# HGRN2 output weights: the low part written by ScalarE and an accumulating DMA instead of VectorE

## The chip, the cores and the metric

The kernel runs on one core of one Trainium2 chip. The metric is the device time of one execution in microseconds; the time before is the median of three runs, 319.05 us (318.77 to 319.17). A profile of one execution goes with it, and the trace that it was made from.

## The reference

Two layers work on a sequence of 256 tokens with 1024 features. The first is native sparse attention, the second HGRN2, a gated linear recurrence. Each layer is

```
x <- x + W_out( mixer(RMSNorm(x)) * silu(z) )
```

and a last RMSNorm closes the trunk. For HGRN2 (`hgrn2_mixer`) the end of the layer is: `o` from the recurrence, divided by its root mean square per head, times `g_norm`, times `silu(z)`, and then the product with `hg_w_out`, a 1024 x 1024 matrix in float32. All inputs and outputs are float32.

## The kernel before

**Splitting.** TensorE takes its operands as fp32r, a rounded float32. To keep accuracy every weight and every activation is split in two: a high part, the value rounded to fp32r, and a low part, the raw value minus the high part. A product is then three matmuls: high weights with high activations, high with low, low with high. ScalarE writes the high part of a weight (`w_hi`, L865, a copy with rounding), VectorE subtracts it from the raw weight and writes the low part (`w_lo`, L1105). Activations go the same way: ScalarE writes `h_hi` (L908), VectorE `h_lo` (L1236).

**Units.** All weights are cut into 19 units of 1024 rows and 512 columns, 2 MB each. Units 0 to 8 belong to the first layer, 9 to 18 to the second; the last two, V_O0 and V_O1, are the left and right half of HGRN2's output matrix, V_Z0 and V_Z1 ahead of them the halves of its gate. Raw weights alternate between two buffers `raw_0` and `raw_1`, split ones between two slots of `w_hi` and `w_lo`. A unit is split in four quarters of two row blocks, 128 x 1024 elements or 512 KB each. After V_O1 no unit follows, so its raw buffer and that of V_O0 are not loaded again.

**Order.** TensorE's work is one list, `SCHEDULE`, written out by hand as strings of letters (`ORDER`, `H_ORDER`, L81 and L83). ScalarE, VectorE and GpSimd each walk through the same list and do, after the step that fills a bank, what that step asks of them. All are in-order queues. `SPREAD` and `LAG` (L225, L229) give, for each quarter, the place in this list at which ScalarE rounds it and VectorE subtracts it. For V_O0 ScalarE's places are: quarter 0 after the step that computes `o` for the first token tile and first head half, quarters 1 and 2 behind the first piece of the second V_Z1 product, quarter 3 after the second cross step. All four quarters of V_O1 stand behind the first piece of V_O0's first product.

**The end of the list.** In order: the second `z` product of V_Z1 into bank 3; the transposes `yT` of the first token tile (banks 4 and 5); `o` of the second token tile, first head half into bank 2, second into bank 3; V_O0 for the first token tile, in four pieces of two row blocks (six matmuls each), with `yT` of the second tile after the third piece; V_O1 for the first tile, three pieces; then V_O0 and V_O1 for the second tile, interleaved, with the fourth piece of V_O1's first tile after two pieces of V_O0's. A bank can be written again when its reader has emptied it: bank 3 by the SiLU of ScalarE (L995) that writes `z_hg`. Before a V_O product of a tile TensorE waits until both halves of its transposed y are split. In `parts` (L591) it waits, for each row block, until the quarter's low part is there (`lo_done`, one count for all units).

**GpSimd** multiplies `z_hg` by the norm's weights (L1551) and issues three loads of a row broadcast to 128 partitions, the last of them `final_norm` (L1554).

Of the kernel before, what the change touches and what calls it, by code (L numbers as in the profile page):

```python
# [33 lines left out]
NQ = 4  # L34
# [7 lines left out]
ALU = mybir.AluOpType  # L42
ACT = mybir.ActivationFunctionType
# [9 lines left out]
V_V0, V_V1, V_F0, V_Q0, V_F1, V_Q1, V_Z0, V_Z1, V_O0, V_O1 = range(9, 19)  # L53
NRAW = 2
# [165 lines left out]
def split_count(u, kk):  # L220

    return kk + 1 if u == 0 else KT + NQ * (u - 1) + kk // 2 + 1


SPREAD = {U_KW: (0, 0, 3, 2), U_Q0: (7, 6, 29, 0), U_Q1: (0, 59, 13, 61), U_Z0: (0, 0, 4, 2), U_Z1: (3, 8, 5, 0), U_O0: (22, 18, 7, 37), U_O1: (44, 82, 83, 135), V_V0: (0, 2, 2, 2), V_V1: (0, 0, 26, 21), V_F0: (0, 0, 41, 5), V_Q0: (11, 3, 19, 73), V_F1: (0, 0, 6, 2), V_Q1: (3, 2, 26, 12), V_Z0: (1, 6, 2, 0), V_Z1: (2, 0, 14, 49), V_O0: (1, 3, 2, 5), V_O1: (5, 0, 2, 3)}  # L225
GATED_LAG = 6
CMP_LAG = 3
GATED_AT = [max(LAST[("pv", job)], LAST[Z_GROUPS[-1]] + job) for job in range(4)]
LAG = {U_O0: 1, U_O1: 5, V_Z0: 4, U_Z0: 1, U_Q1: 10, V_O1: 2, V_Q0: 8, V_F1: 3, V_Z1: 4, V_F0: 8, V_V1: 2, U_Z1: 4, U_KW: 2, U_Q0: 2, V_V0: 1, V_O0: 2, V_Q1: 4}  # L229
SPLIT_HI_AT, SPLIT_LO_AT = split_places()  # L230


def program(nc, t_in, out):
    with ExitStack() as ctx:
# [6 lines left out]
        raw = [raw_0[:, :, 0:UW], raw_1[:]]  # L241
        wg = raw_0[:, :, UW:UW + GW]
        w_hi = sb("w_hi", [P, 2, KT, UW], FR)
        w_lo = sb("w_lo", [P, 2, KT, UW], FR)
# [91 lines left out]
        def sem(name):  # L336
            return ctx.enter_context(nc.semaphore(name))
# [14 lines left out]
        g_in = [sem(f"g_in{i}") for i in range(4)]  # L352
        hi_done = sem("hi_done")
        lo_done = sem("lo_done")
        ident_zero = sem("ident_zero")
        ident_in = sem("ident_in")
        pv_done = sem("pv_done")
# [147 lines left out]
        def split_parts(u, q):  # L505


            if u not in (U_Z0, U_Z1):
                sl = slice(2 * q, 2 * q + 2)
                return [(w_hi[:, u % 2, sl], raw[u % NRAW][:, sl], w_lo[:, u % 2, sl])]  # L510
            tile = lambda w, kk: w[:, u % 2, kk].rearrange("p (r g d) -> p r g d", r=R, d=HD)
            return [(tile(w_hi, kk), raw[u % NRAW][:, kk].rearrange("p (g r d) -> p r g d", r=R, d=HD), tile(w_lo, kk))
                    for kk in (2 * q, 2 * q + 1)]
# [73 lines left out]
        def _(pe):  # L587
# [2 lines left out]

            def parts(u, kk):  # L591

                pe.wait_ge(lo_done, split_count(u, kk))

            def act_ready(L, t, u):

# [9 lines left out]
            for n, (step, banks) in enumerate(SCHEDULE):  # L606
# [15 lines left out]
                if kind == "hT":  # L622
                    _, L, t, q = step
# [5 lines left out]
                    src = x[:, t] if L == 0 else xn_1 if t == 0 else y_hg[:, t]  # L629
                    per_bank = 4 if L else 2  # L630
                    for j in range(per_bank):
                        c = (per_bank * q + j) * P
                        m = nc.tensor.transpose(ps[:, j * P:(j + 1) * P], src[:, c:c + P], ident[:])  # L633
                elif kind == "gc":
                    pe.wait_ge(ident_in, 1)
                    pe.wait_ge(g_cols_in, 16)
                    m = nc.tensor.transpose(ps[:, 0:KT], g_rows[0:KT], ident[0:KT, 0:KT])
                elif kind == "rs":
                    pe.wait_ge(ones_set, 1)
                    pe.wait_ge(diag_set, TT)  # L640
                    for t in range(TT):
                        m = mm(ps[:, t * P:(t + 1) * P], ones, diag[:, t], t == 0, t == 1)
                elif kind == "pa" and step[1] == 0:

                    _, u, t, sl = step
                    kk = sl
# [4 lines left out]
                    for low in ("h", "w") if t == 0 else ("w", "h"):  # L651
                        if low == "h":
                            wait_taken(pe, ("hT", 0, t, kk // 2))
                            m = mm(ps[:], h_lo[:, kk, t * P:(t + 1) * P], w_hi[:, u, kk], False, t == 1 and kk == KT - 1)
                        else:
                            parts(u, kk)
                            m = mm(ps[:], hi, w_lo[:, u, kk], False, t == 0 and kk == KT - 1)
                elif kind == "pa":

                    _, u, t, sl = step  # L660
# [5 lines left out]
                    for kk in (2 * sl, 2 * sl + 1):  # L666
# [4 lines left out]
                        m = mm(ps[:], h_lo[:, kk, t * P:(t + 1) * P], w_hi[:, u % 2, kk], False, kk == KT - 1)  # L671
# [146 lines left out]
                elif kind == "o":  # L818
                    _, c, hh = step
# [34 lines left out]
        def _(act):  # L854
            def split_hi(u, quarters=range(NQ)):

                if u >= 2:
                    wait_unit_used(act, u - 2)
                if u >= NRAW:
                    act.wait_ge(raw_in[u % NRAW], raw_count(u))  # L860
                for q in quarters:
                    if u == 1:
                        act.wait_ge(second_in[q // 2], 16)
                    for dst, src, _ in split_parts(u, q):
                        m = nc.scalar.activation(dst, src, ACT.Copy)  # L865
                    m.then_inc(hi_done, 1)

            def h0_hi_part(t, kk):
# [217 lines left out]
        def _(dve):  # L1086
# [13 lines left out]
            def split_lo(u, quarters=range(NQ)):  # L1100

                for q in quarters:
                    dve.wait_ge(hi_done, split_count(u, 2 * q))
                    for hi, src, lo in split_parts(u, q):
                        m = V.tensor_tensor(lo, src, hi.bitcast(F32), ALU.subtract)  # L1105
                    m.then_inc(lo_done, 1)
# [106 lines left out]
            for n, (step, _) in enumerate(SCHEDULE):  # L1213
# [275 lines left out]
                        dve.wait_ge(z_tanh, group + 1)  # L1489
                        V.scalar_tensor_tensor(z_rows(group), bk(zk)[:], 1.0, z_rows(group), ALU.add, ALU.mult).then_inc(taken(zk), 1)  # L1490
                for u, q in SPLIT_LO_AT.get(n, []):
                    split_lo(u, [q])


        @block.gpsimd
        def _(pool):
            GP = nc.gpsimd
            row = lambda ap: ap.unsqueeze(0).broadcast_to([P, D])
            GP.memset(one_cols[:], 1.0).then_inc(one_cols_set, 1)
            GP.memset(ident[:], 0.0).then_inc(ident_zero, 1)  # L1500
            pool.wait_ge(ident_zero, 1)
            GP.affine_select(ident[:], ident[:], [[-1, P]], ALU.not_equal, 1.0, base=0, channel_multiplier=1).then_inc(ident_in, 1)
            GP.memset(vc_hi[:].bitcast(F32), 0.0).then_inc(zeros, 1)
            GP.memset(vc_lo[:].bitcast(F32), 0.0).then_inc(zeros, 1)
            GP.memset(wg_two[:, :, GW:HD].bitcast(F32), 0.0).then_inc(wg_pad, 1)


            for n, (step, _) in enumerate(SCHEDULE):
                kind, key = step[0], bank_key(step)
                if LAST.get(key) == n:  # L1510
                    if kind == "pa" and step[1] in (U_KS, U_KW, U_Q0, U_Q1):
                        u, t = step[1], step[2]
                        j = STAGE.index((u, t))
                        is_k = u in (U_KS, U_KW)
                        w = (G if is_k else 8) * HD

                        if is_k:
                            pool.wait_ge(r_ab, j + 1)
                        else:
                            wait_taken(pool, key)  # L1520
                        if j >= 2:
                            wait_full(pool, ("stage", j - 2))
                        r = rp[:, 2 + j % 2]
                        if is_k:
                            twice = lambda ap: bc(ap.rearrange("p (g d) -> p g d", d=HD), 2, 2)
                            GP.tensor_tensor(r.rearrange("p (g u d) -> p g u d", u=2, d=HD), twice(rp[:, 0, 0:w]),
                                             twice(rp[:, 1, 0:w]), ALU.add).then_inc(r_sum, 1)
                        else:
                            GP.tensor_tensor(r, rp[:, 0], rp[:, 1], ALU.add).then_inc(r_sum, 1)
                    elif kind == "pt":  # L1530
                        it = step[1]
                        if it == 0:
                            for first in range(NS):
                                scale_item(pool, first)
                        if it + NS < NI:
                            scale_item(pool, it + NS)
                        if it + NS == NI - 1:
                            pool.wait_ge(z_scaled, 4)
                            pool.dma_start(g_row[:], row(t_in["norm_w"][1])).then_inc(g_in[2], 16)
                    elif step == ("lev", 0, 1, 1):  # L1540
                        for hh in range(2):
                            for c in range(TT):
                                wait_full(pool, ("lev", 0, hh, c))
                        GP.memset(attn[:, :, :, 0:HD], 0.0).then_inc(attn_zero, 1)
                    elif kind == "pa" and step[1] in (V_Z0, V_Z1):
                        u, t = step[1], step[2]
                        wait_taken(pool, key)
                        pool.wait_ge(g_in[1], 16)
                        pool.wait_ge(qk_up, 2 * LAST_LV)
                        zs = z_hg[:, t, (u - V_Z0) * UW:(u - V_Z0 + 1) * UW]  # L1550
                        GP.tensor_tensor(zs, zs, g_row[:, (u - V_Z0) * UW:(u - V_Z0 + 1) * UW], ALU.mult).then_inc(z_g, 1)  # L1551
                        if u == V_Z1 and t == 1:
                            pool.wait_ge(z_g, 4)
                            pool.dma_start(g_row[:], row(t_in["final_norm"])).then_inc(g_in[3], 16)  # L1554
                    if key == ("hT", 1, 1, 1):
                        wait_full(pool, key)
                        pool.wait_ge(normed, TT)
                        pool.dma_start(l_land, t_in["c_levels"]).then_inc(levels_in, 16)
                        pool.dma_start(g_row[:], row(t_in["hg_norm"])).then_inc(g_in[1], 16)


# [54 lines left out]
```

## Time and profile before

| what | us |
|---|---|
| timed runs, median (lowest to highest) | 319.05 (318.77 to 319.17) |
| span of the profiled execution, first to last instruction | 316.8 |
| median less span: what lies around the span | 2.25 |
| TensorE busy | 307.6 |
| VectorE busy | 240.4 |
| ScalarE busy | 183.8 |
| GpSimd busy | 47.0 |
| `w_lo` subtractions, 80 over the whole kernel | 86.8 |
| `w_hi` copies, 80 over the whole kernel | 72.6 |

The profile gives the execution's time as its span; no separate total of that one execution is listed, so the median of the timed runs stands beside it. Busy times are sums over the whole span; the engines run side by side, so they do not add up. A matmul counts as busy from its start to its modelled end, and one begins before the last has ended, so the distance between two starts (0.227 us for 512 columns at the end of the kernel) says more than the length of one (0.39 us).

### The profile page before, as it was taken

The numbers are of one execution on the slowest core, as the hardware profiler recorded it, in microseconds if no ns is written. First come the engines' busy times: TensorE is split into PE (matmuls) and PEld (weight loads), VectorE is DVE, ScalarE is ACT, GpSimd is POOL, SyncE is SP. The second block draws the span as 40 slices with busy tenths as digits, with TensorE's granted clock in tenths as the row PEclk, the third lists the DMA queues.
The fourth block names the chain that finished last, engine by engine and source line by source line (L and its number), as shares of the span: only waits on it lengthen the run. The fifth ranks groups of instructions, "written<-read, shape, count | busy, mean of one in ns | idle before, by whom it ended". The sixth has DMA issues, their size and how long they took to land.

```text
span 316.8 us, 5853 instructions
## 1 busy us (share of the span) xinstructions
PE 307.6 (97%) x2228; PEld 262.8 (83%) x2228; DVE 240.4 (76%) x423; ACT 183.8 (58%) x387; POOL 47.0 (15%) x51
## 2 busy tenths in 40 slices
PE   7999999999999999999999999999999989999993
PEld 5899788878899788877788889999997768888882
DVE  3969987899799878988748824477878997498941
ACT  4885262467794775866545744775264307897432
POOL 1003003031412341656000100000000100222000
PEclk9999999999999999999999999999999999999998
DMA  7999894756604800160270984374915233002011
GB/s 226 398 383 356 275 371 149 240 228 139 128 2 92 177 0 2 24 241 2 72 263 6 357 290 155 115 260 134 336 69 173 94 129 142 1 2 66 2 66 66
DMA packets 27819, 49.34 MB, mean 156 GB/s; under 512 B 2376, under 2 KB 6736, under 8 KB 27792
## 3 DMA queue, kind: packets, MB, share of 16 engines
q1 hardware_dynamic: 24896, 44.32, 43.0%
q10 hardware_dynamic: 2384, 2.63, 2.5%
q0 software_dynamic: 512, 2.03, 1.9%
q8 instruction: 18, 0.29, 0.4%
q14 instruction: 9, 0.07, 0.1%
HBM read 47.92 MB, written 1.05 MB: 155 GB/s over the span
## 4 chain that ended last, share of the span: by engine, by line
PE 78%; DVE 15%; issue 3%; DMA 2%; ACT 1%; SPq 0%; DVEq 0%; ACTq 0%
PE bank L589 73%; DVE w_lo L1105 3%; PE bank L768 2%; DVE nmax L1353 2%; DMA x_res<-in_x 2%; DVE qk L1164 1%; DVE prob_t L1365 1%; PE bank L633 1%; PE bank L691 1%; ACT prob L974 1%; DVE y_hg L1433 1%; DVE zT L1309 1%; PE bank L835 1%; DVE y_hg L1427 0%; DVE q L1280 0%
## 5 line engine op out<-in xcount | busy, mean ns | idle before, releaser
L1105 DVE TENSOR_TENSOR w_lo<-raw,w_hi 128x1024 fp32r<-128x1024 f32 (+1 forms) x80 | 86.8, 1138 | 19.3 <-ACT w_hi L865 19.3
L865 ACT ACTIVATE w_hi<-raw 128x1024 fp32r<-128x1024 f32 (+1 forms) x80 | 72.6, 966 | 15.7 <-PE bank L589 12.4
L589 PE MATMUL bank<-w_hi,h_hi 128*128 128x512 f32 x192 | 78.0, 406 | 0.0
L589 PE MATMUL bank<-w_hi,h_lo 128*128 128x512 f32 x192 | 75.1, 391 | 0.0
L589 PE MATMUL bank<-w_lo,h_hi 128*128 128x512 f32 x192 | 74.9, 390 | 0.0
L589 PE MATMUL bank<-h_hi,w_hi 128*128 128x256 f32 x224 | 64.7, 289 | 0.0
L589 PE MATMUL bank<-h_hi,w_lo 128*128 128x256 f32 x224 | 63.4, 283 | 0.0
L589 PE MATMUL bank<-h_lo,w_hi 128*128 128x256 f32 x224 | 63.4, 283 | 0.0
L589 PEld LDWEIGHTS bank<-h_lo,w_hi 128*128 128x128 f32 x224 | 42.9, 192 | 0.3
L589 PEld LDWEIGHTS bank<-h_hi,w_hi 128*128 128x128 f32 x224 | 43.0, 192 | 0.2
L589 PEld LDWEIGHTS bank<-h_hi,w_lo 128*128 128x128 f32 x224 | 42.9, 192 | 0.0
L589 PEld LDWEIGHTS bank<-w_hi,h_lo 128*128 128x128 f32 x192 | 36.0, 188 | 7.7
L589 PEld LDWEIGHTS bank<-w_hi,h_hi 128*128 128x128 f32 x192 | 36.2, 188 | 7.6 <-issue 1.0
L589 PEld LDWEIGHTS bank<-w_lo,h_hi 128*128 128x128 f32 x192 | 36.2, 188 | 6.5
L974 ACT ACTIVATE prob<-bank,nmax 128x128 f32<-128x128 f32 (+1 forms) x64 | 26.2, 421 | 15.3 <-DVE nmax L1353 12.2
L502 POOL TENSOR_TENSOR prob<-prob,scl 128x512 f32<-128x512 f32 x24 | 26.7, 1114 | 39.2 <-DVE scl L1136 19.8
L1164 DVE TENSOR_TENSOR qk<-qk,ft 128x1024 f32<-128x1024 f32 x12 | 14.5, 1229 | 4.9 <-PE bank L589 4.9
L1353 DVE TENSOR_REDUCE nmax<-bank 128x2 f32<-128x512 f32 (+1 forms) x24 | 16.4, 682 | 0.9 <-PE bank L589 0.8
L589 PEld LDWEIGHTS bank<-qk 128*64 128x64 f32 (+1 forms) x368 | 13.9, 140 | 3.7 <-issue 3.6
L589 PE MATMUL bank<-k,q 128*128 128x256 f32 x96 | 16.3, 296 | 0.0
L589 PE MATMUL bank<-qk 128*64 128x32 f32 (+2 forms) x368 | 14.7, 226 | 1.3 <-DVE qk L1164 1.3
L768 PE MATMUL bank<-ident,prob 128*128 128x128 f32 x96 | 14.2, 275 | 0.0
(207 smaller groups left out, 400.4 us busy)
## 6 DMA issues: line engine op xcount, KB each, us to landing
raw<-in_hg SPq DMA_DIRECT2D x16, 1024.0 KB, 7.0
raw<-in_nsa SPq DMA_DIRECT2D x10, 1024.0 KB, 7.6
raw<-in_nsa_out SPq DMA_DIRECT2D x8, 512.0 KB, 8.3
raw<-in_hg_out SPq DMA_DIRECT2D x4, 1024.0 KB, 6.2
raw<-in_nsa SPq DMA_DIRECT2D x2, 1120.0 KB, 7.4
raw<-in_nsa SPq DMA_DIRECT2D x8, 256.0 KB, 5.8
w<-in_w1k SPq DMA_DIRECT2D x2, 1024.0 KB, 12.8
w<-in_w1v ACTq DMA_DIRECT2D x2, 1024.0 KB, 6.8
```

Of the source, the lines that this page charges most:

```text
L502: nc.gpsimd.tensor_tensor(v(pb_), v(pb_), bc(scl[:, it, 0:nb], 512 // nb, 2), ALU.mult).then_inc(scaled, 1)
L589: return nc.tensor.matmul(o, lhsT, rhs, start=start, stop=stop, skip_group_check=True)
L633: m = nc.tensor.transpose(ps[:, j * P:(j + 1) * P], src[:, c:c + P], ident[:])
L691: m = nc.tensor.transpose(ps[:, c * P:(c + 1) * P], rp[:, 2 + j % 2, c * P:(c + 1) * P], ident[:])
L768: m = nc.tensor.transpose(ps[:, c * P:(c + 1) * P], probs[:, prob_slot(it), c * P:(c + 1) * P], ident[:])
L835: m = nc.tensor.transpose(ps[:, j * P:(j + 1) * P], y_hg[:, c, col:col + P], ident[:])
L865: m = nc.scalar.activation(dst, src, ACT.Copy)
L974: m = nc.scalar.activation(probs[:, prob_slot(it), c * w:(c + 1) * w], ps[:, c * w:(c + 1) * w], ACT.Exp, bias=nmax[:, it, c:c + 1], accum ...
L1105: m = V.tensor_tensor(lo, src, hi.bitcast(F32), ALU.subtract)
L1164: V.tensor_tensor(both, both, factor, ALU.mult).then_inc(qk_up, 1)
L1309: V.tensor_tensor(both(z_rows(Z_GROUPS.index(key))), both(ps[:]), bc(rs_row, 2, 1), ALU.mult).then_inc(z_scaled, 1)
L1353: V.tensor_reduce(nmax[:, it, 0:nb], ps[:].rearrange("p (a b) -> p a b", a=nb), AX.X, ALU.max, negate=True).then_inc(rowmax, 1)
```

## The change

For the two units V_O0 and V_O1 VectorE's subtraction is left out. Behind each rounded copy ScalarE writes the same raw values again, rounded and with the sign turned, into the place of the low part. GpSimd waits for that and issues a DMA that adds the raw values to it in SBUF. What then stands there is raw minus rounded. TensorE waits for the DMA's own semaphore, one for each quarter. The places in the list stay; the DMA's place is that of ScalarE's rounding.

```diff
+ADDED = (V_O0, V_O1)
...
+        lo_added = {(u, q): sem(f"lo_added{u}_{q}") for u in ADDED for q in range(NQ)}
...
             def parts(u, kk):
 
-                pe.wait_ge(lo_done, split_count(u, kk))
+                if u in ADDED:
+                    pe.wait_ge(lo_added[u, kk // 2], 16)
+                else:
+                    pe.wait_ge(lo_done, split_count(u, kk))
...
-                    for dst, src, _ in split_parts(u, q):
+                    for dst, src, low in split_parts(u, q):
                         m = nc.scalar.activation(dst, src, ACT.Copy)
+                        if u in ADDED:
+                            m = nc.scalar.activation(low, src, ACT.Copy, scale=-1.0)
                     m.then_inc(hi_done, 1)
...
                 for u, q in SPLIT_LO_AT.get(n, []):
-                    split_lo(u, [q])
+                    if u not in ADDED:
+                        split_lo(u, [q])
...
+                for u, q in SPLIT_HI_AT.get(n, []):
+                    if u in ADDED:
+                        pool.wait_ge(hi_done, split_count(u, 2 * q))
+                        pool.dma_start(w_lo[:, u % 2, 2 * q:2 * q + 2], raw[u % NRAW][:, 2 * q:2 * q + 2],
+                                       accum_op=ALU.add).then_inc(lo_added[u, q], 16)
```

## Rows read from the trace of the kernel before

**Rows 1.** The page: the span, and busy us with share and instructions.

```profile
span 316.8 us, 5853 instructions
...
PE 307.6 (97%) x2228; PEld 262.8 (83%) x2228; DVE 240.4 (76%) x423; ACT 183.8 (58%) x387; POOL 47.0 (15%) x51
```

**Rows 2.** Chain that ended last, 275 to 317 us: start, us, what.

```profile
274.97 9.38 PE bank L589 x57
...
293.80 17.72 PE bank L589 x78
...
312.86 0.75 DVE y_hg L1399
```

**Rows 3.** Windows: PE, PEld, DVE, ACT, POOL busy; granted clock, DMA share, GB/s.

```profile
280.00:285.00 5.00, 5.00 (x28) 4.20 (x28) 4.96 (x7) 4.98 (x6) 0.00 (x0) 1.00 0.00 0
...
290.00:295.00 5.00, 5.00 (x27) 4.21 (x26) 4.64 (x8) 4.99 (x7) 0.00 (x0) 1.00 0.09 29
```

**Rows 4.** Timeline, PE, 286 to 300 us: start, us, engine, line, operation.

```profile
286.84 0.39 PE L589 MATMUL bank<-v_hg,attn 128*128 128x128 f32 x2
...
288.55 0.48 PE L589 MATMUL bank<-w_hi,h_hi 128*128 128x512 f32 x1
...
295.03 0.39 PE L589 MATMUL bank<-w_hi,h_hi 128*128 128x512 f32 x1
...
299.11 0.39 PE L589 MATMUL bank<-w_hi,h_hi 128*128 128x512 f32 x1
```

**Rows 5.** Timeline, ACT, 276 to 296 us, columns as in rows 4.

```profile
276.75 1.06 ACT L865 ACTIVATE w_hi<-raw 128x1024 fp32r<-128x1024 f32 x1
...
279.81 1.99 ACT L865 ACTIVATE w_hi<-raw 128x1024 fp32r<-128x1024 f32 x2
...
282.67 1.06 ACT L865 ACTIVATE w_hi<-raw 128x1024 fp32r<-128x1024 f32 x1
...
285.04 0.60 ACT L995 ACTIVATE z_hg<-bank 128x512 f32<-128x512 f32 x1
285.53 1.08 ACT L908 ACTIVATE h_hi<-bank 128x512 fp32r<-128x512 f32 x2
...
288.83 0.60 ACT L1029 ACTIVATE fg<-bank 128x512 f32<-128x512 f32 x1 [1.19 <-PE bank L589]
...
290.95 3.89 ACT L865 ACTIVATE w_hi<-raw 128x1024 fp32r<-128x1024 f32 x4
294.75 1.05 ACT L908 ACTIVATE h_hi<-bank 128x512 fp32r<-128x512 f32 x2
```

**Rows 6.** Timeline, DVE, 281 to 299 us, columns as in rows 4.

```profile
281.39 4.62 DVE L1105 TENSOR_TENSOR w_lo<-raw,w_hi 128x1024 fp32r<-128x1024 f32 x4
...
292.52 4.62 DVE L1105 TENSOR_TENSOR w_lo<-raw,w_hi 128x1024 fp32r<-128x1024 f32 x4
297.06 1.28 DVE L1236 TENSOR_TENSOR h_lo<-bank,h_hi 128x512 fp32r<-128x512 f32 x2
```

**Rows 7.** DMA issues by tile, KB each, us to landing; last, landings of `raw`, 240 us on.

```profile
raw<-in_hg_out SPq DMA_DIRECT2D x4, 1024.0 KB, 6.2
...
g_row<-in_final_norm POOLq DMA_DIRECT2D x1, 512.0 KB, 3.9
out<-y_hg SPq DMA_DIRECT2D x2, 256.0 KB, 2.5
...
DMA to landing us min/median/max: 5.0/6.2/7.4
```

**Rows 8.** Windows, columns as in rows 3: a stretch of loads, and the end.

```profile
176.00:178.00 2.00, 2.00 (x15) 1.71 (x14) 2.00 (x3) 1.51 (x3) 0.00 (x0) 1.00 1.05 405
...
313.50:314.00 0.50, 0.00 (x0) 0.00 (x0) 0.11 (x1) 0.08 (x1) 0.00 (x0) 1.00 0.00 0
314.00:314.50 0.50, 0.00 (x0) 0.00 (x0) 0.00 (x0) 0.00 (x0) 0.00 (x0) 0.56 0.01 4
...
316.00:316.80 0.80, 0.00 (x0) 0.00 (x0) 0.00 (x0) 0.00 (x0) 0.00 (x0) 0.50 0.00 0
```

## The prediction

> **What bounds the kernel now.** I read the page first, then the chain of waits over the last 42 us, then busy time by windows there, and last the timelines of TensorE, ScalarE and VectorE between 275 and 300 us, where the two changed units are split. The page shows TensorE busy for 97% of a span of 316.8 us [rows 1]. The chain of waits is TensorE's own matmuls without a break from 275 us until its last one ends at 311.5 us; behind it stands only the closing norm [rows 2]. The windows say the same: in 280 to 285 and 290 to 295 us TensorE is busy for 5.00 of 5.00 us at full clock. ScalarE is nearly as full there, 4.98 and 4.99 us [rows 3]. So in this stretch nothing but TensorE sets the end, and the second engine without room is the one that gets more work.
>
> Two distances matter for what follows. V_O0's low parts are written from 281.39 us on, four in 4.62 us, and TensorE first needs one at 288.55 us [rows 4, 6]: cover of several microseconds. V_O1's are written from 292.52 us, four in 4.62 us, so the first is done at about 293.7 us; TensorE starts on V_O1 at 295.03 us [rows 4, 6]. There the cover is 1.3 us.
>
> **The change part by part.** *Removed:* eight subtractions of VectorE, 2 x 4.62 = 9.24 us [rows 6]. No TensorE wait stands behind them (5.00 of 5.00, rows 3), so they give back nothing. VectorE becomes idle; what is late next is ScalarE and the new DMAs.
>
> *Added on ScalarE:* eight activations of the size of the rounding copies. Two of these in a row take 1.99 us and four 3.89 us [rows 5]; the difference is 0.95 us per instruction, and one alone ends 1.06 us after its start. The sign turn is a scale factor. No row shows this copy with a scale from SBUF at this size, so I bound it by 0.95 us (as without) and 1.1 us, and take 0.95.
>
> For V_O0 that is 4 x 0.95 = 3.80 us, all in front of instructions that other engines wait for. The first low copy goes between two squares and moves only the square root by 0.95 us, which TensorE does not feel (its transposes of y follow at 284 us). After all four, the SiLU that empties bank 3 moves from 285.04 to 288.84 us and ends at 289.44 [rows 5]. The second head group of `o` for the second token tile writes into that same bank 3; TensorE began it at 286.84 us, halfway through the `o` matmuls that end at 288.55 [rows 4], and now begins at about 289.49: **+2.65 us**. The copies of the transposed y, 285.53 before, start at 289.33 and end at 290.4; VectorE's subtraction (0.64 us each, rows 6) follows by 291.1. V_O0's matmuls would start at 288.55 + 2.65 = 291.20, so this adds nothing more.
>
> Everything that hangs on `o` now moves by 2.65 us. ScalarE's last square goes from 288.83 to 291.48, and V_O1's rounding starts at 290.95 + 2.65 = 293.60 instead of 290.95 [rows 5]. There each quarter takes 2 x 0.95, and its low copy ends 2.00 us after its first start: the four quarters are ready for the DMA at 295.60, 297.50, 299.40 and 301.30.
>
> *Added on GpSimd's queue:* eight accumulating DMAs of 512 KB, SBUF to SBUF, each behind a wait for its quarter. Behind V_O0's four stands GpSimd's last multiply of z, which waits for that same SiLU (289.44) in any case, and behind it the load of the last norm's weights, needed at the first V_O0 result and so ten microseconds later. V_O0's quarters are ready at 278.75, 282.76, 284.66 and 287.52 and are first read from 291.2 us on, one each 1.36 us (six matmuls of 0.227): covered up to a landing of some 8 us. V_O1's are not covered.
>
> No row shows an accumulating DMA. The nearest: 512 KB on the same queue land 3.9 us after issue, 256 KB from SBUF 2.5 us, 1 MB loads 5.0 us at best and 7.4 at worst, when two share the engines [rows 7]. The lower bound is 2.5 us, the upper 7.4. The accumulation has to read source and destination, 1 MB for 512 KB written. I take it as a 1 MB transfer: landing L = 5.0 us, and engines busy for T = 1.05 MB / 405 GB/s = 2.6 us [rows 7, 8]. T exceeds the 1.90 us between two quarters, so the four queue up.
>
> The Trainium skill, "DMA: Bandwidth & Descriptors", section "Anatomy of one DMA — SWDGE (gpsimd) path", puts such a DMA at 2.0 us plus its bytes at 436 GB/s, 3.2 us for 512 KB; with that price the sum below would be 3.2 + 1.65 = +4.85 us. The trace's 512 KB on that queue take 3.9 [rows 7], longer than the rule, so the row stands.
>
> *The sum.* TensorE would be ready for V_O1 at 295.03 + 2.65 = 297.68. The first three quarters land at 300.60, 303.20 and 305.80. The third's six matmuls end at 307.16; before, that point was 299.11 us [rows 4]. **Shift: 8.05 us.** (In general it is L + 2T - 2.15, or L + 1.65 where T stays under 1.90.) The transposed y of the second tile, whose copies now stand behind eight V_O1 copies, start at 293.60 + 7.60 = 301.2 and are split by 303.05: inside the DMA's wait; alone they would give +3.9 us. The fourth quarter lands at 308.4, wanted at 309.9. The closing norm follows its last matmul as before. The profiled execution goes from a span of 316.8 to about 324.85 us. The median of the timed runs, 319.05, stands 2.25 us above that span for what lies around it; kept, this gives 319.05 + 8.05 = **327.1 us**.
>
> **The rivals.**
> *The accumulation is dearer than a copy of its bytes.* If reads and write pass one path, 1.5 MB at 405 GB/s is T = 3.9 and L = 5.0 + 1.3 = 6.3 us: shift 6.3 + 7.8 - 2.15 = 11.95, 331.0 us. For it: no row shows the adding path. Against: loads read and write at full rate at once.
>
> *It is as quick as the plain transfers.* L from 2.5 to 4.0 us with T = 1.3 gives +4.15 to +5.65, 323.2 to 324.7 us; the 3.9 us row speaks for it, the doubled read against it.
>
> *The clock falls in the new gaps.* TensorE's last matmul ends at 311.5; the granted clock stands at 1.00 until 314.0 and then falls to 0.56 and 0.50 [rows 2, 8]: 2.4 GHz to 1.2 after about 2.5 us of idling. The new gaps are 2.65 us (before `o`) and 2.9 us (before V_O1). Half a clock makes 0.227 us per matmul 0.45; if it stays low as long as the gap lasted, 2.65 us of work takes twice that and up to 2.65 us are lost, some of it inside later waits. I take +2: 329.1 us. The Trainium skill, "TensorE: Matmul & The Clock Gate", Part 1, calls the low rate the default which activity lifts; the fall at the end agrees. Against: nowhere before the end does a pause lower the clock.
>
> *Not slower.* The added ScalarE work is swallowed by slack. Bank 3 is emptied at 285.64 and wanted at 286.84, so 1.2 us or 0.3 us per low copy are free, and V_O1's first quarter would have to land within 2.8 us. If an added copy cost under 0.3 us in the stream and the DMA landed at its lower bound, the time would be 319.05 us as before, since the freed VectorE gives nothing back. Against: ScalarE at 4.98 of 5.00 and 0.95 us for each like instruction.
>
> *The change doesn't do what it says:* VectorE could still subtract as well. The guard in its loop excludes that, so I give it no chance.
>
> **How the numbers follow.** Forecast with L + 2T between 7.8 and 12.5 us: 0.50, times 324.7 to 329.4, likeliest 327.1. Dearer accumulation 0.16, clock 0.17, quick DMA 0.13, not slower 0.04. The range 323.5 to 333.0 leaves out the not-slower case, the lowest part of the quick one, and the far end of the dear one (beyond T of about 4.6), under 2 in 10 together. A measurement of this kernel can tell about 0.2%, 0.64 us, from no change. Of the not-slower case, three quarters fall within it; the rest is for a wait on VectorE that the trace does not show: faster 0.01, same 0.03, slower 0.96.
>
> **What would show it.** Right: VectorE's eight subtractions are gone; ScalarE shows eight pairs of 128x1024 copies; the SiLU into z starts near 288.8 us; TensorE has a gap of about 2.6 us inside the `o` matmuls that ends with it, and a second before V_O1 that ends with a DMA landing; between V_O1's first three quarters TensorE pauses 2.6 - 1.36 = 1.2 us each. Wrong: if TensorE runs through `o` unbroken, the ScalarE step fails; if the second gap ends with VectorE's subtraction of the transposed y near 303 us, the DMA was quick; if pauses between quarters are near 0.5 us, T is under 1.90; matmuls at 0.45 us would show the clock. A time under 320 us would refute the whole of it.

## The result, and the profile after

The change made the kernel slower: 329.37 us (329.13 to 330.58) against 318.91 us, a ratio of 1.0339 with a 95% interval of 1.0327 to 1.0352. That is +10.46 us where +8.05 was forecast, 329.4 us where 327.1 was, inside the range of 323.5 to 333.0. The profiled execution took 329.29 us around a span of 327.2.

The page after, first the span and the busy times (to be held against [rows 1]), then the group of VectorE's subtractions, which has 72 where there were 80, and 77.5 us where there were 86.8:

```profile
span 327.2 us, 5861 instructions
...
PE 310.7 (95%) x2228; PEld 263.7 (81%) x2228; DVE 231.3 (71%) x415; ACT 191.3 (58%) x395; POOL 55.0 (17%) x59
...
L1112 DVE TENSOR_TENSOR w_lo<-raw,w_hi 128x1024 fp32r<-128x1024 f32 (+1 forms) x72 | 77.5, 1129 | 19.3 <-ACT w_hi L870 19.2
```

The chain of waits after, from 270 us on (start, us, what). Before, it was TensorE alone [rows 2]. Now ScalarE holds it through both splits, and a DMA of 8.20 us hands it back to TensorE at 307.95 us:

```profile
276.75 1.06 ACT w_hi L870
...
287.52 1.28 ACT L1002
288.80 0.01 issue
288.81 0.61 ACT z_hg L1002
...
293.67 1.04 ACT w_hi L870
...
299.75 8.20 DMA w_lo<-raw
307.95 0.04 issue
307.99 13.91 PE bank L591 x60
```

ScalarE's timeline after. The pairs `w_hi`, `w_lo` follow each other every 0.95 us; the SiLU that was at 285.04 is at 288.81, the copies of the transposed y that were at 285.53 are at 289.31, V_O1's first copy that was at 290.95 is at 293.67 [rows 5], and the last copies of y come behind all eight:

```profile
285.50 1.05 ACT L870 ACTIVATE w_hi<-raw 128x1024 fp32r<-128x1024 f32 x1
286.45 1.05 ACT L872 ACTIVATE w_lo<-raw 128x1024 fp32r<-128x1024 f32 x1
287.52 1.28 ACT L1002 ACT_TABLE_LOAD   x1
288.81 0.60 ACT L1002 ACTIVATE z_hg<-bank 128x512 f32<-128x512 f32 x1
289.31 1.08 ACT L915 ACTIVATE h_hi<-bank 128x512 fp32r<-128x512 f32 x2
...
293.67 1.04 ACT L870 ACTIVATE w_hi<-raw 128x1024 fp32r<-128x1024 f32 x1
...
301.25 1.05 ACT L915 ACTIVATE h_hi<-bank 128x512 fp32r<-128x512 f32 x2
```

TensorE's timeline after, the places where it stood, with the idle time and its releaser in brackets. The first row is `yT` of the first tile, the second the second head half of `o`, the third V_O0's first matmul, then the first matmuls of V_O1's first, second and third quarter [rows 4]:

```profile
285.18 1.09 PE L840 MATMUL bank<-ident,y_hg 128*128 128x128 f32 x8 [0.83 <-ACT attx L1030]
...
289.46 0.49 PE L591 MATMUL bank<-v_hg,attn 128*128 128x128 f32 x2 [1.40 <-ACT z_hg L1002]
...
291.48 0.47 PE L591 MATMUL bank<-w_hi,h_hi 128*128 128x512 f32 x1
...
301.15 0.77 PE L591 MATMUL bank<-w_hi,h_hi 128*128 128x512 f32 x1 [3.06 <-DMA w_lo<-raw]
...
304.18 0.58 PE L591 MATMUL bank<-w_hi,h_hi 128*128 128x512 f32 x1
...
307.99 0.50 PE L591 MATMUL bank<-w_hi,h_hi 128*128 128x512 f32 x1 [2.10 <-DMA w_lo<-raw]
```

V_O1's first three quarters end at 309.48 us, before at 299.11 [rows 4]: a shift of 10.37 us, which is the whole loss within 0.1 us. It has two parts. V_O0 begins 2.93 us late (291.48 against 288.55). The other 7.44 us arise at V_O1, whose quarters begin when their DMAs have landed: 5.16 us of them TensorE stands idle for a DMA (3.06 and 2.10), the rest are slower matmuls and restarts between the landings.

GpSimd's timeline after, its first three issues for V_O1:

```profile
295.96 1.20 POOL L1571 DMA_DIRECT2D w_lo<-raw  x1 [4.31 <-ACT w_lo L872]
297.85 1.18 POOL L1571 DMA_DIRECT2D w_lo<-raw  x1 [0.68 <-ACT w_lo L872]
299.75 1.18 POOL L1571 DMA_DIRECT2D w_lo<-raw  x1 [0.72 <-ACT w_lo L872]
```

And the landings of all eight, from the view of the tile `w_lo` after:

```profile
DMA to landing us min/median/max: 4.6/5.5/8.9
```

One by one V_O1's four land 5.1, 6.3, 8.2 and 8.9 us after their issue began, at 301.02, 304.13, 307.95 and 310.49 us. Issued 1.9 us apart, they arrive 3.1, 3.8 and 2.5 us apart, so each takes longer than the one before. TensorE's first matmul on each of the first three follows the landing within 0.13 us.

### The profile page after: what moved, and what is told of

It reads as the page before. It is cut to its first block, busy times and chain, and to the rows that moved or that the text cites. A ratio compares the mean times of both kernels' runs of the same rounds, so it can differ in the third digit from the quotient of the medians.

```text
span 327.2 us, 5861 instructions
## 1 busy us (share of the span) xinstructions
PE 310.7 (95%) x2228; PEld 263.7 (81%) x2228; DVE 231.3 (71%) x415; ACT 191.3 (58%) x395; POOL 55.0 (17%) x59
## 3 DMA queue, kind: packets, MB, share of 16 engines
HBM read 47.92 MB, written 1.05 MB: 150 GB/s over the span
## 4 chain that ended last, share of the span: by engine, by line
PE 70%; DVE 15%; ACT 7%; DMA 4%; issue 3%; SPq 0%; DVEq 0%; ACTq 0%
PE bank L591 65%; DVE w_lo L1112 3%; DMA w_lo<-raw 3%; ACT w_hi L870 2%; PE bank L773 2%; ACT w_lo L872 2%; DVE nmax L1360 2%; DMA x_res<-in_x 2%; DVE qk L1171 1%; DVE prob_t L1372 1%; PE bank L638 1%; PE bank L696 1%; ACT prob L981 1%; DVE y_hg L1440 1%; DVE zT L1316 1%
## 5 line engine op out<-in xcount | busy, mean ns | idle before, releaser
L1112 DVE TENSOR_TENSOR w_lo<-raw,w_hi 128x1024 fp32r<-128x1024 f32 (+1 forms) x72 | 77.5, 1129 | 19.3 <-ACT w_hi L870 19.2
L591 PE MATMUL bank<-w_hi,h_hi 128*128 128x512 f32 x192 | 79.0, 412 | 5.3 <-DMA w_lo<-raw 5.2
L870 ACT ACTIVATE w_hi<-raw 128x1024 fp32r<-128x1024 f32 (+1 forms) x80 | 72.9, 966 | 15.7 <-PE bank L591 12.5
L1243 DVE TENSOR_TENSOR h_lo<-bank,h_hi 128x512 fp32r<-128x512 f32 x8 | 5.2, 685 | 15.0 <-ACT h_hi L915 15.0
```

Source lines behind the costliest of these rows:

```text
L591: return nc.tensor.matmul(o, lhsT, rhs, start=start, stop=stop, skip_group_check=True)
L1243: V.tensor_tensor(h_lo[hs], ps[:].rearrange("p (k s) -> p k s", k=4), h_hi[hs].bitcast(F32), ALU.subtract).then_inc(taken(key), 1)
```

## The experiments

All times below are medians; the kernel before took 318.9 us beside each of them.

**ScalarE's part alone.** The turned copies stay, the DMAs go, VectorE subtracts over them as before.

```diff
-                if u in ADDED:
-                    pe.wait_ge(lo_added[u, kk // 2], 16)
-                else:
-                    pe.wait_ge(lo_done, split_count(u, kk))
+                pe.wait_ge(lo_done, split_count(u, kk))
...
-                    if u not in ADDED:
-                        split_lo(u, [q])
+                    split_lo(u, [q])
...
-                for u, q in SPLIT_HI_AT.get(n, []):
-                    if u in ADDED:
-                        pool.wait_ge(hi_done, split_count(u, 2 * q))
-                        pool.dma_start(...)
```

> ScalarE writes the eight sign-turned copies as in the changed kernel, but no DMA follows; VectorE subtracts over them as in the kernel before. My theory, that ScalarE's copies alone cost TensorE the gap inside the o matmuls (2.7 to 2.9 us) and then hold back the transposed y of the second tile: the o matmuls wait for the SiLU until about 289.5 us, VectorE's subtraction of that y ends near 303.9 instead of 298.3 us, shift 4.8 us, about 323.7 us. Rival, that the loss comes from the DMAs and ScalarE has room: 318.9 to 319.5 us.

Measured 323.77 us, ratio 1.0157 (1.0140 to 1.0174): +4.87, with 4.8 expected. TensorE's waits in this run, 275 to 322 us (who waited for whom, us in total, times, longest):

```profile
PE bank L591 <- DVE h_lo L1240: 1.6, 1, 1.6
PE bank L591 <- ACT z_hg L999: 1.4, 1, 1.4
PE bank L837 <- ACT attx L1027: 0.8, 1, 0.8
```

ScalarE had no room: eight copies of 0.95 us that nobody reads cost 4.87 us by themselves, near half of the whole loss. They first hold `attx` and the SiLU, then the transposed y of the second tile. With the change the second delay lies under the wait for the DMAs, so this run's 4.87 us are not a term of the 10.46.

**The two units apart.**

```diff
-ADDED = (V_O0, V_O1)
+ADDED = (V_O0,)        # one run
+ADDED = (V_O1,)        # the other
...
-                    pe.wait_ge(lo_done, split_count(u, kk))
+                    pe.wait_ge(lo_done, split_count(u, kk) - NQ * (u == V_O1))   # V_O0 alone
```

> Only V_O0 goes the new way, V_O1 as before. My theory: only the gap behind the SiLU is left, 2.7 to 2.95 us, and VectorE keeps pace with V_O1 behind it; 321.8 us. Rival, that V_O0's DMAs are late as well: TensorE waits for a landing before V_O0, 323 us or more.

> Only V_O1 goes the new way, V_O0 as before. My theory: no gap inside o; ScalarE begins with V_O1 at 290.95 us, the third quarter lands near 305.2 us, shift 7.6 us, 326.5 us, so that the two units' losses add up to that of both (2.9 + 7.6 = 10.5). Rival, that the landings hide behind work when the first gap is gone: under 323 us.

V_O0 alone: 321.43 us, ratio 1.0081 (1.0066 to 1.0096), +2.53, with 2.9 expected. From 275 us on TensorE waits for `attx` and the SiLU, 0.8 and 1.4 us, and for no landing; V_O0's DMAs (4.6 to 5.5 us to land) are hidden. V_O1 alone: 326.64 us, ratio 1.0256 (1.0225 to 1.0287), +7.74, with 7.6 expected. From 275 us on its only waits are for DMAs:

```profile
298.42 0.77 PE L591 MATMUL bank<-w_hi,h_hi 128*128 128x512 f32 x1 [3.28 <-DMA w_lo<-raw]
...
305.28 0.50 PE L591 MATMUL bank<-w_hi,h_hi 128*128 128x512 f32 x1 [2.11 <-DMA w_lo<-raw]
```

The two add up to 10.27 of 10.46 us: two mechanisms, one in each unit.

**A plain copy in place of the addition.**

```diff
-                                       accum_op=ALU.add).then_inc(lo_added[u, q], 16)
+                                       ).then_inc(lo_added[u, q], 16)
```

> The eight DMAs copy the raw weights over the low parts instead of adding them (the low parts are then wrong, the work is the same). My theory, that the second read of the accumulation sets the pace: the DMAs of V_O1 take about 1.5 us of engine time instead of 3.0, no longer queue at a spacing of 1.9 us, the third lands near 304 us instead of 307.95, shift about 5.7 us, 324.7 us. Rival, that GpSimd's issue time and the 2 KB rows set the pace and adding is free: 329 us as with the change.

Measured 324.94 us, ratio 1.0190 (1.0175 to 1.0205): +6.04, with 5.7 expected. GpSimd's issues of V_O0's first and V_O1's first quarter in this run's timeline:

```profile
278.82 0.57 POOL L1571 DMA_DIRECT2D w_lo<-raw  x1
...
295.72 0.70 POOL L1571 DMA_DIRECT2D w_lo<-raw  x1 [4.31 <-ACT w_lo L872]
```

And its DMA issues by tile, with KB of each and the median us to landing:

```profile
w_lo<-raw POOLq DMA_DIRECT2D x8, 512.0 KB, 3.0
```

The same bytes without the addition land 3.0 us after issue in the median instead of 5.5, and GpSimd's issue is shorter too (0.57 against 0.91, 0.70 against 1.20 us). The addition is 4.4 us of the loss; the rival, that adding is free, falls. The page's packet times of GpSimd's queue (9.0% of 16 engines over 327.2 us with the change, 5.7% of 323.1 here, 1.9% of 316.8 before) give as an estimate 2.9 us of the engines for each accumulating DMA and 1.55 for each plain one.

**Rows of 4 KB for V_O1.** V_O1's raw weights lie in the wider of the two buffers, in pieces of 2 KB with gaps; here they are packed.

```diff
+        packed = bass.AP(raw_0, 0, [[KT * (UW + GW), P], [UW, KT], [1, UW]])
+        raw_of = lambda u: packed if u == V_O1 else raw[u % NRAW]
```

> V_O1's raw weights lie in their buffer without gaps between the row blocks, so that its DMAs move rows of 4 KB instead of 2 KB, as V_O0's do. Theory, that the row length sets GpSimd's issue time (0.85 against 1.2 us) and part of the engine time (2.7 against 3.0 us): the first quarter lands about 0.5 us earlier, the third near 306 us instead of 307.95, 327.4 us. Rival, that only the bytes count: 329.4 us.

Measured 328.46 us, ratio 1.0326 (1.0296 to 1.0356): about half of the gain expected. GpSimd's issue of V_O1's first quarter and TensorE's first matmul on the first and third quarter, from the timeline of this run:

```profile
295.81 0.87 POOL L1573 DMA_DIRECT2D w_lo<-raw  x1 [4.29 <-ACT w_lo L874]
...
300.50 0.47 PE L593 MATMUL bank<-w_hi,h_hi 128*128 128x512 f32 x1 [2.53 <-DMA w_lo<-raw]
...
307.20 0.50 PE L593 MATMUL bank<-w_hi,h_hi 128*128 128x512 f32 x1 [2.23 <-DMA w_lo<-raw]
```

The first quarter lands 4.6 instead of 5.1 us after issue, as expected; the third comes near 307.15 and not near 306. What kept it shows in the DMA semaphore. Each DMA raises it by sixteen single updates, for which the kernel waits; I take them as one from each of the sixteen DMA engines. From the trace's DMA records, the first, the fifteenth and the last of these sixteen writes for V_O1's quarters (the semaphore itself counts each about 0.3 us later, so 307.64 here is the landing at 307.95), and the start of the one 16 KB load of the instruction queue in this stretch (us from the span's start):

```
                first quarter         second                third                 instruction load
change          300.51 300.67 300.68  303.31 303.68 303.78  306.03 306.58 307.64  304.83
4 KB rows       299.87 300.00 300.01  302.58 302.86 302.90  305.17 305.55 306.85  303.91
plain copy      298.34 298.48 298.50  300.18 300.33 300.58  302.10 302.26 303.25  300.58
matmuls in gap  300.14 300.33 301.51  302.94 303.41 304.05  305.72 306.23 306.59  296.30
```

In each of these runs one update is about 1 us behind the other fifteen (0.99 to 1.30) at the first quarter that lands after the 16 KB load; in the last line the distance then shrinks, to 0.64 and 0.36 us. V_O1 alone shows it as well: load at 302.12 us, third quarter 1.07 us behind. The load itself takes 0.96 to 1.44 us. The trace does not name the engine of a packet; that the late engine is the one that carried the load is inferred. The late update and not the fifteen others decides when TensorE goes on. In the run with 4 KB rows it cost 1.30 us of the third quarter.

**Keeping the clock up.** With the change the granted clock falls behind the gap before V_O1. Windows after (PE, PEld, DVE, ACT, POOL busy; clock, DMA share, GB/s):

```profile
297.00:299.00 2.00, 1.09 (x5) 0.56 (x3) 0.00 (x0) 2.00 (x3) 1.32 (x2) 1.00 0.71 124
299.00:301.00 2.00, 0.00 (x0) 0.00 (x0) 0.00 (x0) 2.00 (x3) 1.21 (x2) 0.99 1.04 173
301.00:303.00 2.00, 1.85 (x5) 1.50 (x6) 1.14 (x2) 1.30 (x3) 1.18 (x1) 0.50 1.11 187
303.00:305.00 2.00, 1.87 (x6) 1.07 (x5) 1.97 (x4) 0.64 (x2) 0.00 (x0) 0.66 1.12 189
```

The first run fills the gap with matmuls that nobody reads:

```diff
+                    if key == ("pa", V_O1, 0) and sl == 0:
+                        for _ in range(13):
+                            mm(bank[4][:], h_hi[:, 0, 0:P], w_hi[:, V_O0 % 2, 0], True, True)
```

> Thirteen matmuls that nobody reads stand in the gap before V_O1, 3 us of work in a bank that is free, so that the clock does not fall. Theory, that the fall costs nothing, since the two quarters computed at half clock end before the third lands: the first two quarters run at 0.227 us per matmul, TensorE waits 1.2 us longer for the third, 329.4 us within 0.4. Rival, that the lost 1.2 us reach the end: 328.2 us.

Measured 328.19 us, ratio 1.0297 (1.0283 to 1.0311): 1.2 us better than the change, as the rival had it. The clock stayed at 1.00. But TensorE still waited for each quarter's landing:

```profile
301.91 0.50 PE L591 MATMUL bank<-w_hi,h_hi 128*128 128x512 f32 x1 [1.22 <-DMA w_lo<-raw]
...
304.43 0.50 PE L591 MATMUL bank<-w_hi,h_hi 128*128 128x512 f32 x1 [0.87 <-DMA w_lo<-raw]
...
306.94 0.50 PE L591 MATMUL bank<-w_hi,h_hi 128*128 128x512 f32 x1 [0.86 <-DMA w_lo<-raw]
```

So the run had changed two things: the clock, and the instruction load, which came at 296.30 and hit the first quarter instead of the third (last line of the table above). The next two runs were to separate them: the change once more, and the change with fourteen tiny matmuls (seven in the code, each recorded as two) in the other gap, which should move the load and leave the clock to fall.

```diff
+                if step == ("o", 1, 1):
+                    wait_taken(pe, ("cross", 1))
+                    for _ in range(7):
+                        mm(bank[6][:, 0:32], ident[:], ident[:, 0:32], True, True)
```

> The changed kernel once more, on the same chip as the next one: 329.4 us within 0.4; in its trace one of the sixteen DMA engines tells of the third V_O1 quarter about 1 us after the other fifteen, just behind a 16 KB packet of the instruction queue at about 304.8 us.

> Fourteen small matmuls that nobody reads (32 columns) stand in the gap inside the o matmuls, where TensorE waits for the SiLU. They leave the gap before V_O1 empty, so that the clock falls there as with the change, but move TensorE's place in its instruction stream by as much as the thirteen matmuls of the run that kept the clock up. Theory, that this run gained 1.2 us because the 16 KB instruction load came before the quarters of V_O1 and not between them: the load comes near 296.5 us, the third quarter lands about 1 us earlier, 328.2 us. Rival, that the clock made the gain: 329.4 us.

Measured 329.30 us, ratio 1.0344 (1.0303 to 1.0386), and 329.32 us, ratio 1.0338 (1.0310 to 1.0365). In the first the load comes at 304.88 us and the third quarter's last update 1.08 us behind the fifteenth, as expected. As a separation the second run failed: the load stayed at 304.26 us, so that what sets its moment is open. It answers the clock's half all the same. In its profile TensorE stayed at half clock much longer, through all twelve matmuls of the first two quarters, and still stood waiting for the third (windows, then TensorE's timeline of this run):

```profile
301.00:303.00 2.00, 2.00 (x6) 1.50 (x5) 1.58 (x3) 0.87 (x2) 1.18 (x1) 0.50 1.12 188
303.00:305.00 2.00, 1.88 (x5) 1.07 (x4) 1.59 (x3) 1.02 (x3) 0.00 (x0) 0.50 1.11 189
305.00:307.00 2.00, 1.67 (x4) 0.75 (x3) 0.00 (x0) 0.00 (x0) 0.00 (x0) 0.55 1.12 195
```

```profile
307.59 0.50 PE L591 MATMUL bank<-w_hi,h_hi 128*128 128x512 f32 x1 [0.92 <-DMA w_lo<-raw]
```

In this profiled run the half clock cost nothing: the landing came later than the slowed matmuls ended. Five profiles agree: the third quarter's first matmul stands 0.04 to 0.05 us behind its landing with the clock down (the change, its repeat, this run) as with the clock up (the filled gap, and the 4 KB rows, where the gap before V_O1 was 2.53 us and the clock stayed at 1.00). That holds for the profiled executions alone: in the five kernels with this gap unfilled (the change, its repeat, this run, the 4 KB rows, V_O1 alone) one execution of four took 1.3 to 2.4 us longer than the middle one of the rest, with the gap filled 0.8 at most, and no long one was profiled, so that a cost of the clock in them stays open.

The gain of the filled gap goes in its profile with the earlier landing of the third quarter, 306.90 against 307.95 us. Of these 1.05 us, 0.36 stand there from the first 25 us of the execution on, long before the code that differs. The other 0.69 are a landing that takes 7.51 us instead of 8.20, and that goes with the moved load; that the load causes it rests on the runs in the table, not on a run that moved the load alone.

**The same trade where VectorE is ahead of TensorE.** From 250 to 260 us the kernel before has VectorE at 10.00 of 10.00 us, ScalarE at 1.75, and TensorE waits for VectorE's `qk`, 1.3 us in two waits. The next run gives the new way to V_Z1's last two quarters, with ScalarE's part right behind the first two, and leaves V_O0 and V_O1 as before. A control moves ScalarE's rounding alone, without the turned copies and the DMAs.

```diff
-V_Z1: (2, 0, 14, 49)
+V_Z1: (2, 0, 0, 0)
...
-ADDED = (V_O0, V_O1)
+ADDED = {(V_Z1, q) for q in (2, 3)}
...
```

> The new way for two other quarters, the last two of V_Z1; V_O0 and V_O1 as in the kernel before. ScalarE rounds them and writes the turned copies at 243 to 247 us, where it idles 6 us before, GpSimd's DMAs land by about 250.5 and 253, TensorE needs them at 256.1 and 261.3; VectorE is full from 248 to 262 us and loses 2.3 us of work there. Theory, that the trade pays where VectorE and not ScalarE is the one ahead of TensorE: the two waits for VectorE's qk (0.94 and 0.40 us) go, 317.4 to 317.8 us. Rival, that the DMAs beside the load of V_O0's raw weights land after 256 us, or that other waits take the place: 318.9 us or more.

> Control for the last one: the kernel before with V_Z1's last two quarters rounded by ScalarE as early as there, VectorE's subtractions of them left at their place in the list. Theory: no change, 318.9 us within 0.3. Rival, that the earlier rounding alone gives the gain: 317.6 us.

Measured 317.19 us, ratio 0.9952 (0.9940 to 0.9965), with 317.4 to 317.8 expected, and the control 318.88 us, ratio 1.0002 (0.9993 to 1.0011), with 318.9 expected. The kernel with V_Z1's two quarters is faster than the kernel before and than the change. The windows from 250 to 260 us, first of the kernel before:

```profile
250.00:260.00 10.00, 8.86 (x156) 7.31 (x152) 10.00 (x17) 1.75 (x2) 0.00 (x0) 1.00 0.16 46
```

and of the run with V_Z1's two quarters:

```profile
250.00:260.00 10.00, 10.00 (x184) 8.52 (x181) 9.44 (x18) 0.00 (x0) 0.00 (x0) 1.00 0.80 232
```

TensorE runs through and VectorE has slack. The two DMAs, 5.1 and 6.6 us to land beside other loads, were issued at 245.21 and 247.10 us, and the first matmul that needs one is at 255.89. In the control both waits stand as before, 0.91 and 0.41 us.

## Why the prediction was right, and where its sum was short

*TensorE sets the end and VectorE's relief gives nothing:* right. With the turned copies VectorE was idle for 7.5 us before the transposed y, and nothing got faster.

*0.95 us for each turned copy, and the chain to the SiLU:* right in size (0.95 between starts; SiLU at 288.81, forecast 288.84), and `o`'s second half went on at 289.46 (forecast 289.49). One wait was left out on the way. "TensorE does not feel" was said of the first low copy and of y; but `yT` also writes bank 4, which the copy to `attx` has to empty first, and that copy had moved by 2.84 us (281.71 to 284.55). TensorE waited 0.83 us there. It cost nothing more, since the wait for the SiLU behind it shrank from the forecast 2.65 to 1.40 us. One step was wrong: that the split of the transposed y "adds nothing more". It ended at 291.22 us, and V_O0 began 0.26 us behind it, 2.93 and not 2.65 us late:

```profile
289.93 1.29 DVE L1243 TENSOR_TENSOR h_lo<-bank,h_hi 128x512 fp32r<-128x512 f32 x2 [7.51 <-ACT h_hi L915]
```

The same 0.25 to 0.26 us stand between this split and V_O0 with ScalarE's part alone and with V_O0 alone. These 0.28 us cost nothing in the end, since TensorE would have waited for V_O1's first DMA that much longer.

*V_O1's copies:* forecast at 293.60, measured 293.67. *The transposed y of the second tile:* split by 303.05 forecast, 303.15 measured, inside the DMAs' wait, as said; the run with ScalarE's part alone showed what it costs uncovered.

*The DMAs:* the mechanism was right, the term L + 2T was too small. Forecast was the third landing at 305.80; it was at 307.95. From its own pieces: the first quarter landed at 301.02 and not 300.60, most of it since GpSimd began the issue 0.3 us after ScalarE's copy ended (the landing took 5.05 us, where L was 5.0); the next two followed after 3.0 and 2.9 us (fifteenth updates in the table) where T was 2.6; and the last update was 1.06 us late, which no step had. 0.4 + 0.7 + 1.06 = 2.2 us, against 2.15 missing at the landing. So T was mis-sized by 0.3 to 0.4 us, and half of the miss is an event that the sum did not contain. From ready to third landing it took 12.35 us (295.60 to 307.95) where L + 2T was put at 10.2, and 7.8 to 12.5 was allowed: the time came out near the far edge of the forecast's own interval.

The idea behind T, that an accumulation reads twice the bytes, fits in size: 5.5 us to land against 3.0 for the plain copy, 2.9 us of the engines against 1.55, and 187 and 189 GB/s in the windows after where the loads reached 405 [rows 8]. No run shows the two reads themselves; any other cost of the addition that doubles the time would look the same. The Trainium skill, "DMA: Bandwidth & Descriptors", section "Anatomy of one DMA — SWDGE (gpsimd) path", gives 2.0 us plus the bytes at 436 GB/s, 3.2 us here. For the plain copy the trace agrees (3.0 us); for the accumulation it does not (4.6 us at best), and the measurement decides. The Trainium skill, "DMA: Bandwidth & Descriptors", section "Rules for kernel authors", has an accumulating DMA read its destination and write it later, which fits the longer time.

*The pauses between quarters* were forecast at 1.2 us each. With the change there is hardly one before the second, since matmuls at half clock filled it, and 2.10 us before the third. With the clock up they were 0.87 and 0.86 us.

*The rival of the clock*, with a chance of 0.17 and a price of 2 us, came in as an event and not as a price: the clock fell behind the 3.06 us gap, to 0.50, which is 1.2 GHz, and in the profiles the next landing covered it. It did not fall in the gap inside `o`, which had become two shorter ones.

*The rival of a dearer accumulation*, 331.0 us, lay 1.6 us above the result, the forecast 2.3 us below; the total is nearer to the rival, but T at 2.9 to 3.0 us is nearer to the forecast's 2.6 than to the rival's 3.9. *The quick DMA*, 323.2 to 324.7 us, is close to what the plain copy gave, 324.94, and not the change. *Not slower* fell with the run of ScalarE's copies alone.

## What to carry to other kernels

Before work is moved to another engine, read that engine's busy share in the very windows in which the work stands: the same trade cost 10.5 us for eight quarters where ScalarE had 0.02 us of 5 free, and gained 1.8 us for two quarters where it was busy for 3.24 of 10 us (240 to 250 us of the kernel before), VectorE held TensorE up, and the DMAs landed 5 us and more before they were needed. A DMA in place of an instruction needs its landing time as lead at every use, and where several follow each other more closely than one takes, the last one's lead counts, 8 us here and not 5. Search for every bank that the delayed engine empties, not only the one that is waited for first.

## What the runs showed that was not expected

- An accumulating DMA takes GpSimd longer to issue than a plain one of the same shape: 0.85 to 0.91 us against 0.53 to 0.57 with rows of 4 KB, 1.18 to 1.20 against 0.70 with rows of 2 KB.
- A landing waits for the last of sixteen updates. One was about 1 us late behind a 16 KB load of the instruction queue, in all four runs of the table; the page has that queue as 18 packets in the whole kernel, which makes it easy to overlook.
- Rows of 2 KB instead of 4 KB cost 0.5 us of the first landing and 0.3 us of issue.
